# A hybrid encoder layer: the mixing stage's end and the stretch before attention reordered

## What was changed

Branch stage: the load of the q weights' high part goes ahead of two stores, and the bias loads wait until it has landed. The gates, squares and transposes of the two bridge steps take another order. The last forward group's decays, root, variance, inputs and scan leave the bridge and go into the first attention tile (i is the head), and the backward group's go to later heads. Mixing: the reordering of h2's channels moves from VectorE's product to ScalarE's scaling, with the transposes reading the unscaled u; the router's, w_down's and h_row's orders follow from natural channel order. The first two pieces of the experts' weights are split in the last mixing step, four more only once the scatters are issued, six in the expert stage (ten and two before). The first gather is issued by the mixing stage; in the expert stage each gather is issued at the end of the tile ahead.

```diff
 # SyncE, last branch step
+                if not following:
+                    sp.wait_ge(branch_mm, BLOCKS)
+                    sp.wait_ge(h_stored[1], 64 * NGRP // 2)
+                    sp.wait_ge(q_hi_stored, 16 * DC)
+                    sp.dma_start(q_hi.bitcast(F32), scr["q_hi"].rearrange("(c p) n -> p c n", p=P)).then_inc(q_hi_in, 16)
                 if front:
                     sp.wait_ge(gates_b, 2 * LC * g)
                     store_group("r_back", r_b[:, :, :], g - 1, rb_stored)
...
-            sp.dma_start(q_hi.bitcast(F32), scr["q_hi"].rearrange("(c p) n -> p c n", p=P)).then_inc(q_hi_in, 16)
+            sp.wait_ge(q_hi_in, 16)
             sp.wait_ge(bias_spread, 16)
 # ScalarE, bridge
             square_q(0)
+            gate(last, 1)
             high_k(0)
-            gate(last, 1)
+            square_k(1)
+            gate(last, 2)
             act.wait_ge(gain_ready, 2)
             high_q(0, 0)
-            square_k(1)
-            gate(last, 2)
             gate(last, 3)
-            square_q(1)
             gelus(last)
             high_k(1)
-            forward_decays(last)
-            root(last)
+            square_q(1)
 # ScalarE, first attention tile
                     if edge == 0:
+                        if i == 0:
+                            act.wait_ge(gates_f, 2 * LC * NGRP)
+                            act.wait_ge(scanned, LC * (NGRP - 1))
+                            decays(NGRP - 1, 0)
                         if i == 1:
+                            tanhs(NGRP - 1, 0)
+                        if i == 2:
+                            square_a()
+                            root(NGRP - 1)
+                        if i == 4:
                             wait(act, r_in, 16)
                             wait(act, scanned, LC * NGRP)
                             decays(NGRP, 1)
-                        if i == 2:
+                        if i == 5:
                             tanhs(NGRP, 1)
-                        if i == 3:
+                        if i == 6:
                             square_a()
-                        if i == 5:
+                        if i == 7:
                             root(NGRP)
 # VectorE, bridge
+            sum_q(0)
             low_k(0)
-            sum_q(0)
             scale_q(0)
+            sum_k(1)
+            gated_inputs(last, 0)
+            scale_k(1)
             low_q(0, 0)
-            sum_k(1)
-            scale_k(1)
-            for pair in range(2):
-                gated_inputs(last, pair)
+            gated_inputs(last, 1)
+            low_k(1)
             sum_q(1)
-            low_k(1)
-            variance(last)
-            dve.wait_ge(xi_ready, 4 * NGRP)
-            inputs(last)
-            scan_forward(last)
 # VectorE, first attention tile
-                    if second and edge == 0:
-                        if i == 4:
+                    if edge == 0:
+                        if i == 2:
+                            variance(NGRP - 1)
+                        if i == 3:
+                            dve.wait_ge(xi_ready, 4 * NGRP)
+                            inputs(NGRP - 1)
+                            scan_forward(NGRP - 1)
+                        if i == 6:
                             variance(NGRP)
-                        if i == 6:
+                        if i == 7:
                             backward_inputs()
-                        if i == 7:
                             for j in range(LC):
                                 scan(j)
 # TensorE, bridge
                     gate_products(NGRP - 1, 1)
-                    transpose_q(t, 0, 0)
                     return
                 if edge == -1:
                     project_kv(0, DC)
                     gate_products(NGRP - 1, 2)
+                    transpose_q(t - 1, 0, 0)
+                    gate_products(NGRP - 1, 3)
                     project_q(0, DC)
-                    gate_products(NGRP - 1, 3)
                     transpose_k(t)
 # mixing: GpSimd, end
                 late.scatter(pool, scr, k)
+            pool.sem_inc(scatters_issued, 1)
             pool.wait_ge(routing.listed, 32 * NT)
             load_list(nc, scr, ring, 0)
+            for i in range(2):
+                nc.gpsimd.memset(ring.add_row[i][:, :], NO_ROW).then_inc(ring.rows_reset, 1)
+                pool.wait_ge(h2_stored[i], 16 * (NT // 2))
+            pool.wait_ge(ring.list_in, 16)
+            nc.gpsimd.tensor_copy(ring.listed[:, :], ring.next_listed[:, :]).then_inc(ring.list_moved, 1)
+            pool.wait_ge(ring.list_moved, 1)
+            gather_rows(nc, scr, ring)
 # mixing: VectorE's product and ScalarE's scaling
-                    nc.vector.tensor_tensor(h2[par][:, :].rearrange("t (a p) -> t p a", p=P),
-                                            x2[par][:, :].rearrange(natural, p=P),
-                                            ln2_row[:, :].rearrange(natural, p=P), ALU.mult).then_inc(u_ready, 1)
+                    nc.vector.tensor_tensor(u[par][:, :], x2[par][:, :], ln2_row[:, :], ALU.mult).then_inc(u_ready, 1)
-                nc.scalar.activation(h2[par][:, :], h2[par][:, :], ACT.Copy, scale=x_scale[par][:, 0:1]).then_inc(h2_ready, 1)
+                nc.scalar.activation(h2[par][:, :].rearrange("t (a p) -> t p a", p=P),
+                                     u[par][:, :].rearrange("t (p a) -> t p a", p=P), ACT.Copy,
+                                     scale=x_scale[par][:, 0:1]).then_inc(h2_ready, 1)
 # mixing: VectorE, end
-            for n in range(FIRST_SPLIT):
-                dve.wait_ge(ring.w_hi_ready, n + 1)
-                nc.vector.tensor_tensor(ring.w_lo[:, n, :], ring.raw[:, n, :], ring.w_hi[:, n, :],
-                                        ALU.subtract).then_inc(ring.w_ready, 1)
+            dve.wait_ge(scatters_issued, 1)
+            for n in range(SPLIT_AHEAD, FIRST_SPLIT):
+                low_w(n)
 # experts: load of w_down, product of h
-        sp.dma_start(slots.rearrange("p k d -> p (k d)"), io["w_down"][rows, :]
-                     .rearrange("(p k) d -> p (k d)", p=P)).then_inc(done, 16)
+        sp.dma_start(slots, io["w_down"][rows, :].rearrange("(k p) d -> p k d", p=P)).then_inc(done, 16)
-                nc.vector.tensor_tensor(h_row[:, cols].rearrange("t (k p) -> t p k", k=2),
-                                        silu[:, cols].rearrange("t (p k) -> t p k", k=2),
-                                        U_ps[half][:, :].rearrange("t (p k) -> t p k", k=2), ALU.mult).then_inc(h_ready, 1)
+                nc.vector.tensor_tensor(h_row[:, cols], silu[:, cols], U_ps[half][:, :], ALU.mult).then_inc(h_ready, 1)
 # experts: GpSimd, one tile
-                    wait_apart(pool, ring.list_in, 16 * t + 16, pool_passed)
-                    nc.gpsimd.tensor_copy(listed[:, :], ring.next_listed[:, :]).then_inc(list_moved, 1)
-                    wait_apart(pool, list_moved, t + 1, pool_passed)
-                    wait_apart(pool, xT_done, t + 1, pool_passed)
-                    gather(t)
                     if next_row is not None:
                         load_list(nc, scr, ring, next_row)
                     add_rows(t)
                     shift(t)
                     wait_apart(pool, gathered, 16 * t + 16, pool_passed)
+                    if next_row is not None:
+                        wait_apart(pool, ring.list_in, 16 * t + 32, pool_passed)
+                        nc.gpsimd.tensor_copy(listed[:, :], ring.next_listed[:, :]).then_inc(list_moved, 1)
+                        wait_apart(pool, list_moved, t + 2, pool_passed)
+                    wait_apart(pool, xT_done, t + 2, pool_passed)
+                    gather_rows(nc, scr, ring)
```

More of the change, by code:

```diff
@@ L62 @@
 TINY = 1e-30
-FIRST_SPLIT = 10
+SPLIT_AHEAD, FIRST_SPLIT = 2, 6
 class Step:
@@ L463, in load_group @@
                 sp.dma_start(buf[:, :, :].rearrange("p c n -> p (c n)"), scr[name][bass.ds(n * P, P), :]).then_inc(done, 16)
-            sp.wait_ge(branch_mm, BLOCKS)
-            sp.wait_ge(h_stored[1], 64 * NGRP // 2)
-            sp.wait_ge(q_hi_stored, 16 * DC)
-            sp.dma_start(q_hi.bitcast(F32), scr["q_hi"].rearrange("(c p) n -> p c n", p=P)).then_inc(q_hi_in, 16)
+            sp.wait_ge(q_hi_in, 16)
             sp.wait_ge(bias_spread, 16)
@@ L1726, in stage_mix @@
         x2 = [sb(f"x2{i}", [P, D]) for i in range(2)]
+        u = [sb(f"u{i}", [P, D]) for i in range(2)]
         h2 = [sb(f"h2{i}", [P, D]) for i in range(2)]
@@ L1767, in stage_mix @@
         logits_ready = sem("logits_ready")
-        stored = [sem(f"stored{i}") for i in range(2)]
+        x2_stored = [sem(f"x2_stored{i}") for i in range(2)]
+        h2_stored = [sem(f"h2_stored{i}") for i in range(2)]
+        scatters_issued = sem("scatters_issued")
         counted = sem("counted")
@@ L1816, in tile_step @@
                     wait(sp, h2_ready, t)
-                    sp.dma_start(scr["h2"][bass.ds((t - 1) * P, P), :], h2[1 - par][:, :]).then_inc(stored[1 - par], 16)
```

(70 more changed lines are left out.)

## The computation

```
h = rmsnorm(x);  q, k, v, xr, gr = split(h @ w_in)
attn = windowed_attention(q, k, v)            # 8 heads, 128-query blocks, 3 key blocks, bias, sink
xc = depthwise_conv(xr)
lru = (scan_forward(a_f, u_f) + scan_backward(a_b, u_b)) * gelu(gr)   # gates r, i from xc
x = x + concat(rmsnorm(attn), rmsnorm(lru)) @ w_out
h2 = rmsnorm(x)
x = x + sum over top-2 of 32 experts: weight * ((silu(h2 @ w_gate[e]) * (h2 @ w_up[e])) @ w_down[e])
```

## Baseline

| what | value |
|---|---|
| time, median of 3 runs (lowest to highest) | 1845.28 us (1844.29 to 1845.44) |
| the profiled execution: its time, its span | 1844.72 us, 1843.1 us |
| TensorE busy over the span | 1716.8 us, 93% |
| VectorE, ScalarE, GpSimd busy | 1155.1, 1045.5, 374.2 us |
| TensorE busy in 250 to 300, 300 to 340, 340 to 380 us | 37.92, 24.59, 35.26 us |
| granted TensorE clock in the same stretches | 0.86, 0.83, 0.96 |
| TensorE busy in 940 to 950, 950 to 960 us | 0, 0 |
| granted clock from 920 to 970 us | 0.50 |
| transposes of q at 302.87 us, waiting for VectorE's q_row | 3.53 us |
| ScalarE's decays, tanh, square, root of the last forward group | 319.97 to 328.1 us |
| ident load of the expert stage, until ScalarE goes on | 954.48 to 956.24 us |
| load of w_down, 1024 KB, from issue to landing | 8.2 us median |
| share of the DMA engines in the slices from 1152 to 1336 us | nine tenths or more |

### One profiled run, no edit

How to read it: one execution, slowest core, us unless ns; L and a number is a source line. 1 busy time by engine, 2 the same in 40 slices (tenths; PEclk the granted TensorE clock), 3 DMA queues, 4 the chain that set the end, 5 groups by cost and what they waited for, 6 DMA issues and landing times. The chain is left out here.

```text
span 1843.1 us, 32456 instructions
## 1 busy us (share of the span) xinstructions
PE 1716.8 (93%) x10651; PEld 1528.3 (83%) x10652; DVE 1155.1 (63%) x1839; ACT 1045.5 (57%) x1648; POOL 374.2 (20%) x448
## 2 busy tenths in 40 slices
PE   6999995799999988999919999999999999999997
PEld 5999994698888877888818888888888888888886
DVE  4565653677777774335555777989758576655561
ACT  3577764777677753222234566777557465544551
POOL 1000001122222212003052222223222222222221
PEclk9999998899999978999959999999999999999998
DMA  8444435444444346667517987999969778675641
GB/s 288 172 166 187 163 149 160 149 138 138 137 137 137 114 172 211 210 214 256 196 58 279 329 306 259 373 382 384 344 209 352 263 261 286 229 253 192 218 158 28
DMA packets 117435, 398.73 MB, mean 216 GB/s; under 512 B 18104, under 2 KB 44176, under 8 KB 92784
## 3 DMA queue, kind: packets, MB, share of 16 engines
q1 hardware_dynamic: 100296, 355.00, 52.4%
q0 software_dynamic: 16960, 42.92, 9.5%
q10 hardware_dynamic: 120, 0.03, 0.0%
HBM read 311.59 MB, written 95.99 MB: 221 GB/s over the span
## 5 line engine op out<-in xcount | busy, mean ns | idle before, releaser
L2276 DVE TENSOR_TENSOR ring_w_lo<-ring_raw,ring_w_hi 128x1024 fp32r<-128x1024 f32 x374 | 441.3, 1219 | 98.7 <-ACT ring_w_hi L2227 96.8
L2227 ACT CAST ring_w_hi<-ring_raw 128x1024 fp32r<-128x1024 f32 x372 | 372.4, 1050 | 11.8 <-PE moe_G_ps L2350 10.0
L2346 PE MATMUL moe_U_ps<-ring_w_hi,moe_x_hi 128*128 128x256 f32 x752 | 214.8, 286 | 0.0
L2350 PE MATMUL moe_U_ps<-ring_w_hi,moe_x_lo 128*128 128x256 f32 x752 | 211.0, 281 | 0.0
L2349 PE MATMUL moe_U_ps<-ring_w_lo,moe_x_hi 128*128 128x256 f32 x752 | 210.8, 280 | 0.0
L1339 PE MATMUL J_ps<-h_area,w_hi 128*128 128x256 f32 x512 | 152.9, 299 | 3.3 <-DVE h_area L905 2.0
L2346 PE MATMUL moe_Y_ps<-ring_w_hi,moe_h_hi 128*128 128x512 f32 x376 | 152.5, 406 | 0.0
L2346 PE MATMUL moe_G_ps<-ring_w_hi,moe_x_hi 128*128 128x512 f32 x376 | 149.8, 398 | 2.4 <-DVE moe_x_lo L2281 2.4
L2349 PE MATMUL moe_G_ps<-ring_w_lo,moe_x_hi 128*128 128x512 f32 x376 | 149.7, 398 | 0.0
L2350 PE MATMUL moe_G_ps<-ring_w_hi,moe_x_lo 128*128 128x512 f32 x376 | 149.7, 398 | 0.0
L2349 PE MATMUL moe_Y_ps<-ring_w_lo,moe_h_hi 128*128 128x512 f32 x376 | 148.4, 395 | 0.0
(11 more groups left out here) (338 smaller groups left out, 4179.0 us busy)
## 6 DMA issues: line engine op xcount, KB each, us to landing
ring_raw<-in_w_gate SPq DMA_DIRECT2D x64, 1024.0 KB, 7.3
ring_raw<-in_w_up SPq DMA_DIRECT2D x64, 1024.0 KB, 6.1
ring_raw<-in_w_down SPq DMA_DIRECT2D x64, 1024.0 KB, 8.2
x_in<-in_x SPq DMA_DIRECT2D x16, 512.0 KB, 3.7
s_h_hi<-h_area SPq DMA_DIRECT2D x16, 512.0 KB, 2.7
s_h_lo<-h_area SPq DMA_DIRECT2D x16, 512.0 KB, 3.6
h_area<-s_h_hi SPq DMA_DIRECT2D x16, 512.0 KB, 5.1
h_area<-s_h_lo SPq DMA_DIRECT2D x16, 512.0 KB, 6.0
```

What stands on the lines that cost most here:

```text
L2227: nc.scalar.copy(w_hi[:, n, :], raw[:, n, :]).then_inc(w_hi_ready, 1)
L2276: nc.vector.tensor_tensor(w_lo[:, n, :], raw[:, n, :], w_hi[:, n, :], ALU.subtract).then_inc(w_ready, 1)
L2346: leading = nc.tensor.matmul(out, hi, w_hi[:, slot, cols], start=first, stop=False)
L2350: return nc.tensor.matmul(out, lo, w_hi[:, slot, cols], start=False, stop=last)
```

## Timing with the edit

The edit saved 1.6% of the run time.

The changed kernel takes 1815.33 us (median of 4 runs, 1813.1 to 1818.12), beside 1844.78 us for the kernel before in the same comparison. The ratio is 0.9844, with a 95% interval of 0.983 to 0.9858: 29 us less. The forecast was 1821 us, with 1811 to 1833. The profiled execution of the changed kernel took 1813.1 us, with a span of 1811.5 us.

The account below looks back on a forecast made before the run. TensorE was taken to bound nearly all of the kernel, so gains come only where it stands still: 17 us up to the second attention tile plus 7 us between mixing and experts, 24 us, giving 1821 us (range 1811 to 1833).

Parts of the forecast that it names:

- early load: Before attention: loading the q weights earlier gives back 8 us of TensorE's wait and about 2 us from its clock.
- recurrence in the first tile: First attention tile: moving the last forward recurrence there removes an 8 us wait of the score products, with 5 us given back.
- stretch before attention: Up to the second attention tile: 8 + 2 + 3.5 + 8 - 5, near 17 us, its start moving from 354.9 to about 338 us.
- change of stages: Between mixing and experts, where TensorE stands for 29.0 us: scatters, first gather and smaller terms together give 7 us.
- expert stage: Expert stage: TensorE waits for nothing worth naming, so the contiguous h product gives nothing.
- q transposes: Before attention: moving the q transposes behind the next products hides most of their 3.5 us wait.
- scatters: End of mixing: the last five list scatters take 1.97 us instead of 0.96; holding the weight splits back gives 5 us.
- the gather runs while the stages change: Between mixing and experts: the first gather runs during the change, no longer behind it, giving about 2 us more.
- The two terms of 0.7 us: Mixing to experts: the last mixing tile's shorter VectorE product gives 0.7 us; moving the ident load there costs about 0.7 us.
- The rival, DMA pieces of 4 KB: Expert stage: w_down loads in 4 KB instead of 8 KB pieces delay 32 experts by 1 us each, 1853 us; slower: 0.04.

## Afterwards

### Why the forecast's direction and size held, and which terms did not

The main cause of the 29 us is the stretch before and in the first attention tile, which became 22.0 us shorter (78.7 to 56.7 us from the last group's first gate products to the second tile). Three parts carry it, each shown by putting it back alone: the early load of the q weights (the second tile then starts 7.7 us later, 1822.28 us in all), the new order of gates and transposes (9.6 us later, 1821.96 us), and the recurrence in the first tile (4.6 us later from the score products on, 1819.85 us). They add up to 21.9 us. The whole times agree within their intervals: the ratio to the kernel before rose from 0.9844 (0.983 to 0.9858) to 0.9888 (0.9863 to 0.9913), 0.9886 (0.9859 to 0.9914) and 0.9872 (0.9847 to 0.9898), so 8.1, 7.7 and 5.2 us. The third interval overlaps that of the changed kernel, and its 4.6 us rest on the trace.

That the forecast of 24 us came so near is in part luck, as its errors offset each other. By the traces the stretch before attention gave 22.0 us where it had 17, the change of stages 2.3 where it had 7, the expert stage 5.8 where it had nothing, and 3.3 us more came from a clock that the change does not control.

**The early load: the wait right, the clock not ensured.** The forecast gave it 8 us of waiting and 2 us of TensorE's clock. In the two profiles compared the first q product came 8.2 us earlier, counted from the gate products, and the products then took 2.1 us less, as the first of them took 0.47 us instead of 0.77. But of the six traces with the early load only three show 0.47 us (behind waits of 3.15 to 3.17 us), and three show 0.77 (behind 3.23 to 3.33 us). So the 2 us came by chance in the profile. With the load alone put back the first q product came 6.4 us later; the second tile came 7.7 us later than in the changed kernel's trace, and 6.1 and 4.4 us later than in two traces that have the same bridge and the lower clock.

**The q transposes: the mis-sized term.** The forecast counted only their wait of 3.5 us. With the order alone put back the second tile started 9.6 us later. The missing part is for the most part a wait of 4.5 us that the trace puts down to "issue". It belonged to a chain over three engines: the last gate products stood behind the second q projection, ScalarE could read them only then, and behind them in its own queue came a table load (1.28 us), the gelu (1.09 us) and the scaling of k that the score products wait for. With the gate products ahead of the projection, TensorE's 5.8 us of projection run beside this. That reading comes from the rows; the orders of the three engines were put back together. The forecast had read TensorE's row and not ScalarE's queue.

**The recurrence in the first tile: right in kind, a little low.** The forecast took 8 us of waiting off and put 5 back, net 3. Putting the recurrence back alone cost 4.6 us. The wait that came back was 10.0 us, so, by this reckoning, 5.4 us of the work show inside the tile.

**The change of stages: a wrong step.** The forecast gave 7 us; up to the second expert tile it was 2.3. The first error is in the scatters: two of the last six still took about 1.9 us, where five had, so they gave 3.2 us and not 5. GPSIMD Engine Reference (the Trainium skill, section Specifications) says that GpSimd shares its SBUF interfaces with VectorE, with contention where a VectorE instruction has two SBUF inputs. The trace agrees, with 0.96 us for a scatter alone and 1.97 us beside the splits, which read two SBUF tensors. The second error is larger: "the gather runs while the stages change" did not happen. With the gather inside mixing the next stage began 9.3 us after the issue of the list load, without it 4.4 to 4.5 us. The gather delayed the change by as much as it saved behind it, and TensorE came to wait for the ident load instead. So from the issue of the list load to TensorE's first transposes 12.0 us passed, and 11.8 before; and the second tile followed them 1.3 us later than before. With the gather put back into the expert stage TensorE began 2.6 us earlier (2.0 to 2.6 against all six traces with the gather in mixing), and the second tile was 3.3 us earlier (69.3 against 72.6 us from the last mixing sum). The step that was judged a gain of 2 us is a loss of about 3. The two terms of 0.7 us, for the shorter VectorE product and for the ident load, no run takes apart; the last six scatters began 1.1 us earlier, counted from the last mixing sum.

**The expert stage: a wrong step.** The forecast said that the contiguous h product gives nothing, since no row shows TensorE waiting. With 8 KB pieces of w_down in both, the kernel with the strided product took 843.2 us from first to last silu and the one with the contiguous product 837.7 us (its rows of w_down meet other channels of h, with the same amount of work), and the whole times were 1817.81 and 1812.29 us: 5.5 us for this term. A tile is 0.05 us longer with the strided product (18.16 against 18.11 us), and in the row of experts with one tile 0.26 us. The product fell from 0.62 to 0.42 us, twice a tile. The ends of the matmuls are modelled, so a TensorE without idle time in the rows can still wait for tenths of a microsecond; at which matmul it does so here was not isolated.

**The rival, DMA pieces of 4 KB: there, but small.** The way to 1853 us was one microsecond lost in each expert. With 8 KB pieces the stage took 837.7 us, where the five traces with 4 KB pieces took 838.2 to 840.3 us: some 1 to 2 us in all, over 32 experts, and not 32. The median landing time of w_down was no sign of it: 8.2 us before, 10.1 us after, and still 9.9 and 9.8 us in the two kernels with 8 KB pieces. What binds is the rate: in the row of single-tile experts the DMA engines were busy throughout, and TensorE's faster tiles (18.25 us) ran the loads' lead down until four tiles took 18.8 to 19.4 us. For ten tiles of that row the kernel before took 185.2 us, the one with the strided product and 8 KB pieces 184.6, and the five traces with the contiguous product and 4 KB pieces 183.5 to 185.0 (184.8 in the changed kernel). With the contiguous product and 8 KB pieces it was 182.8 us. So there the shorter product gave little, and 1.8 us where the pieces were large.

**The rest.** 3.3 us of the profiled difference lie in the last attention tiles, whose code is the same. There TensorE's granted clock was 0.51 before and 0.92 after (stretches: us, busy by engine, clock, DMA share, GB/s; first the kernel before, then the changed one):

```profile
664.00:680.00 16.00, 16.00 (x75) 15.42 (x74) 11.74 (x33) 9.74 (x29) 5.28 (x3) 0.51 0.09 34
```

```profile
644.00:660.00 16.00, 13.94 (x104) 12.76 (x104) 13.65 (x40) 11.32 (x34) 5.28 (x3) 0.92 0.25 90
```

Of eight traces with this code, five took 326.7 to 327.8 us for the attention tiles and three 323.6 us. The five are the kernel before and four kernels that have most of the change in them. So it is not of the change's making; what decides it stays open. Open too are some 2.5 us in the expert stage: with the strided product and the 8 KB pieces it still took 823.3 us from the second silu on, beside 825.9 in the kernel before, and no run takes GpSimd's new order there apart.

### What to carry to other kernels

When a wait of TensorE is put down to "issue", or to an engine that did little, follow the other engines' queues back from the instruction that ended it: an early producer may be stuck behind a table load and behind work that reads a later product, and another order of matmuls, with the other engines' orders to match, can hide all of it (here 9.6 us). A transfer issued by GpSimd at the end of a stage is not free because the next stage needs it: look at when the next stage starts (here 4.9 us later) before counting the overlap. And where a row of experts already fills the DMA engines, a faster tile gains little in that row unless the transfers get faster too. A gain from TensorE's clock that one profile shows has to be looked for in others before it is counted (here three traces of six had it).

### What the runs showed of the hardware

- The first instruction of the next stage came 5.4 to 5.5 us after GpSimd had issued a gather as its last instruction, and 3.8 to 3.9 us after a small list load. The gather needed 4.4 us from the start of its issue until TensorE could read it (934.62 to 938.97 us), the list load about 2.05 us; taken with these, the stage began 2.1 to 2.5 us after the last of GpSimd's transfers would have landed. That the end of a stage waits for them is an inference that fits all the traces, and was not tried by itself.
- In the row of single-tile experts the DMA engines, busy throughout, moved 377 to 384 GB/s, gathers and results included. DMA: Bandwidth & Descriptors (the Trainium skill, section "Where 436 GB/s comes from") gives 435 GB/s as the ceiling of the fabric and about 358 GB/s as the limit of HBM per core, which it gets by dividing 716 GB/s by two cores. With one core running, as here, the rate stands above the second figure and below the first.
- The strided fp32 access cost ScalarE a little more than VectorE (1.0 and 0.8 us for 128x1024). The reordering of h2's channels took VectorE 2.04 us in its product (1.23 without it), and the same reordering took ScalarE 2.15 us in its scaling (1.15 without it), as these rows of mixing show, first of the kernel before, then of the changed one:

```profile
L1939 DVE TENSOR_TENSOR mix_h<-mix_x,mix_ln_row 128x1024 f32<-128x1024 f32 x14 | 28.5, 2039 | 0.8
L1873 ACT ACTIVATE mix_h<-mix_h,mix_x_scale 128x1024 f32<-128x1024 f32 x15 | 17.3, 1152 | 0.0
```

```profile
L1896 ACT ACTIVATE mix_h<-mix_u,mix_x_scale 128x1024 f32<-128x1024 f32 x13 | 27.9, 2145 | 0.0
L1974 DVE TENSOR_TENSOR mix_u<-mix_x,mix_ln_row 128x1024 f32<-128x1024 f32 x13 | 15.9, 1226 | 0.9 <-DVE mix_x L1966 0.6
```
